# Turning raw x instead of normalised rows, with a halved first weight piece

**Profile.** One profiled execution on the slowest core, in us unless ns is written; L12 is line 12 of the kernel. 1 busy time (PEld: TensorE's weight loads), 2 busy tenths in 40 slices (PEclk: granted clock), 3 DMA queues, 4 the chain that ended last, 5 costly groups with the idle time before them and its releaser, 6 DMA issues.

```text
span 1225.2 us, 19277 instructions
## 1 busy us (share of the span) xinstructions
PE 1162.3 (95%) x8020; PEld 659.9 (54%) x8020; DVE 300.5 (25%) x776; ACT 261.2 (21%) x609; POOL 48.7 (4%) x51
## 2 busy tenths in 40 slices
PE   6998999999999999899989999999999999999898
PEld 3445557555555544444448855655555555544443
DVE  3455353111111111111128953411111111111111
ACT  2257420111111111111123661111111111111111
POOL 0000000020000000000002810000000000000000
PEclk9999999999999999999999999999999999999999
DMA  9893026999999999999999333599999999999996
GB/s 336 275 347 138 31 107 263 416 415 408 428 427 429 428 428 428 429 428 431 428 400 414 143 138 137 184 420 422 428 426 427 429 428 428 428 428 428 428 428 263
DMA packets 54595, 436.57 MB, mean 356 GB/s; under 512 B 16273, under 2 KB 16625, under 8 KB 29969
## 3 DMA queue, kind: packets, MB, share of 16 engines
q1 hardware_dynamic: 53296, 434.10, 85.7%
q10 hardware_dynamic: 576, 1.05, 0.2%
q0 software_dynamic: 672, 0.71, 0.2%
HBM read 434.79 MB, written 1.05 MB: 356 GB/s over the span
## 4 chain that ended last, share of the span: by engine, by line
PE 75%; DMA 20%; ACT 2%; DVE 1%; issue 1%; SPq 0%; ACTq 0%; DVEq 0%
PE psum L666 28%; DMA ring<-in_moe_w_up 19%; PE psum L697 13%; PE psum L708 8%; PE psum L462 6%; PE psum L543 5%; PE psum L482 2%; PE psum L653 2%; PE psum L588 2%; PE psum L676 2%; DMA ring<-in_diff_w_in 1%; PE psum L372 1%; PE psum L610 1%; PE psum L389 1%; PE psum L528 1%
## 5 line engine op out<-in xcount | busy, mean ns | idle before, releaser
L666 PE MATMUL psum<-ring,scratch 128*64 128x256 f32 x4096 | 476.5, 381 | 22.4 <-DMA ring<-in_moe_w_gate 13.7
L666 PEld LDWEIGHTS psum<-ring,scratch 128*64 128x64 f32 x4096 | 285.4, 137 | 192.1 <-issue 52.7
L697 PE MATMUL psum<-ring,scratch 128*64 128x512 f32 x1024 | 231.4, 593 | 9.7 <-DMA ring<-in_moe_w_down 8.1
L1442 DVE TENSOR_TENSOR scratch<-scratch,psum 128x256 f32<-128x256 f32 x64 | 38.5, 602 | 514.0 <-ACT scratch L1013 514.0
L697 PEld LDWEIGHTS psum<-ring,scratch 128*64 128x64 f32 x1024 | 73.0, 137 | 131.5 <-issue 122.0
L1024 ACT ACTIVATE scratch<-psum 64x512 f32<-64x512 f32 x128 | 75.7, 592 | 312.7 <-PE psum L697 311.2
L708 PE MATMUL psum<-scratch,router_w 128*128 128x512 f32 x256 | 118.4, 605 | 2.8 <-ACT scratch L1024 2.8
L462 PE MATMUL psum<-ring,hT 128*128 128x512 f32 x192 | 86.8, 604 | 0.9 <-DMA ring<-in_diff_w_in 0.9
L1017 ACT ACTIVATE scratch<-psum 128x256 f32<-128x256 f32 x64 | 24.6, 384 | 261.4 <-PE psum L676 261.4
L708 PEld LDWEIGHTS psum<-scratch,router_w 128*128 128x128 f32 x256 | 46.0, 189 | 62.0 <-issue 62.0
L1013 ACT ACTIVATE scratch<-psum 128x256 f32<-128x256 f32 x64 | 24.6, 384 | 189.2 <-PE psum L666 189.2
(11 more groups left out here) (187 smaller groups left out, 646.2 us busy)
## 6 DMA issues: line engine op xcount, KB each, us to landing
ring<-in_moe_w_gate SPq DMA_DIRECT2D x64, 2048.0 KB, 26.5
ring<-in_moe_w_up SPq DMA_DIRECT2D x64, 2048.0 KB, 27.8
ring<-in_moe_w_down SPq DMA_DIRECT2D x64, 2048.0 KB, 28.3
ring<-in_diff_w_in SPq DMA_DIRECT2D x6, 2048.0 KB, 19.6
ring<-in_conv_w_in SPq DMA_DIRECT2D x4, 2048.0 KB, 31.2
ring<-in_diff_w_out SPq DMA_DIRECT2D x2, 2048.0 KB, 16.1
ring<-in_conv_w_out SPq DMA_DIRECT2D x2, 2048.0 KB, 21.2
x<-in_x SPq DMA_DIRECT2D x2, 512.0 KB, 4.8
```

The costliest lines, as they stand in the source:

```text
L666: mm = pe.matmul(psum[hf * SLOTS:(hf + 1) * SLOTS, bank, col:col + 256], rows_in[:, c, :], w[:, c, hf * 256:(hf + 1) * 256], start=(c == 0 ...
L697: mm = pe.matmul(psum[hf * SLOTS:(hf + 1) * SLOTS, 5, :], moe["hidT"][:, f, :], w[:, f, hf * 512:(hf + 1) * 512], start=(f == 0), stop=(f ...
L1442: V.tensor_tensor(moe["hid"].rearrange("q c k -> q k c"), moe["silu"].rearrange("q (k c) -> q k c", c=FC), psum[:, bank, 256:512].rearrang ...
```

**Starting point.**

- median of 3 runs: 1222.57 us
- the profiled execution: 1227.01 us, span 1225.2 us
- TensorE (PE) busy: 1162.3 us, 95%
- VectorE (DVE), ScalarE (ACT), GpSimd (POOL) busy: 300.5, 261.2, 48.7 us
- moved: 436.57 MB, mean 356 GB/s
- chain that ended last: PE 75%, DMA 20%, ACT 2%, DVE 1%, issue 1%
- PE waits for expert weights (three sources): 13.7, 8.7 and 8.1 us
- PE waits for the first normalised rows: 9.0 us, once

**Computes.**

```python
def rms_norm(x, g, eps=EPS):
    xf = x.astype(jnp.float32)
    y = xf * lax.rsqrt(jnp.mean(xf * xf, axis=-1, keepdims=True) + eps)
    return (y * g.astype(jnp.float32)).astype(x.dtype)

# layer 0: x += diff_attention(rms_norm(x, attn_norm))
    qkv = h @ w_in                        # 1024 x 3072, then q and k: rms_norm per head, rotary
    a = p[:, :, 0] - lam * p[:, :, 1]     # two softmaxes per head, block-causal mask
    o = rms_norm(o, subln_g) * (1.0 - lambda_init);  return o.reshape(B, S, D) @ w_out
# layer 1: x += conformer_conv(rms_norm(x, conv_norm)): w_in 1024 x 2048, GLU, 31 taps,
#          layer norm, silu, w_out 1024 x 1024
# after each: x += hier_moe(rms_norm(x, ffn_norm[i]))
    g_prob = jax.nn.softmax(t @ w_rg + b_rg);  g_p, g_idx = lax.top_k(g_prob, 1)   # 4 groups
    e_all = einsum('nd,gde->nge', t, w_re) + b_re      # 8 experts in each group
    e_top, e_idx = lax.top_k(e_logits, 2)              # two experts of the chosen group
    for e in range(32):                                # all weights are read: 3 x 2 MB each
        hid = jax.nn.silu(t @ w_gate[e]) * (t @ w_up[e])
        y = y + combine[:, e:e + 1] * (hid @ w_down[e])
```

**Change tried.** Attention and both expert phases turn raw x; 1/rms is applied when q, k, v are evicted and when the logits are read, and ScalarE makes the scaled rows `h` of the expert phases. The weights of attention and router change their row order to fit (`(c p)` for `(p c)`), and the router weights are multiplied by the ffn gain on VectorE, during the projections, with a second, differently ordered copy of that gain. The attention's gain comes as eight rows and is turned on TensorE. The first weight piece comes in two halves, one before and one behind the second tile of x. The zeroing matmuls go; the first `combine` starts its banks itself. The convolution's rows are turned ahead of its parameters, which lie in another place. The sync engine awaits the stores instead of ScalarE. Filler matmuls (`keep_awake`) change in number.

```diff
-PARAM_DMAS = 2 * 7
+PARAM_DMAS = 2 * 8
...
-        conv["rows"] = h[:, 1, 0:4, :]
+        conv["rows"] = scratch[:, SCRATCH - BANK:].rearrange("q (a b) -> q a b", a=4)
... sync engine
-            for t in range(NT):
-                sp.dma_start(x[:, t, :], x_in[0, t * P:(t + 1) * P, :]).then_inc(x_loaded[t], 16)
-            sp.dma_start(norm_gain[:, 0, :], p["attn_norm"].rearrange("o (q c) -> q (o c)", c=KC)).then_inc(
+            sp.dma_start(x[:, 0, :], x_in[0, 0:P, :]).then_inc(x_loaded[0], 16)
+            sp.dma_start(att["junk"][0:KC, :], p["attn_norm"].rearrange("o (c q) -> (o c) q", c=KC)).then_inc(
                 first_gain_loaded, 16)
-            load(ATT_BASE, columns(w, IN_ORDER[0]))
+            def chunks(n):
+                return w[:, n * 512:(n + 1) * 512].rearrange("(c p) f -> p c f", c=KC)
+            first = ring[ATT_BASE][:].rearrange("q (c f) -> q c f", c=KC)
+            sp.dma_start(first[:, 0:4], chunks(IN_ORDER[0])[:, 0:4]).then_inc(first_half_loaded, 16)
+            sp.dma_start(x[:, 1, :], x_in[0, P:T, :]).then_inc(x_loaded[1], 16)
+            sp.dma_start(first[:, 4:KC], chunks(IN_ORDER[0])[:, 4:KC]).then_inc(arrived[ATT_BASE], 16)
...
+                sp.dma_start(norm_gain[:, 4 + l, :], p["ffn_norm"][l].rearrange("(c q) -> q c", c=KC),
+                             allow_slow_non_contiguous=True).then_inc(params_loaded, 16)
                 sp.dma_start(router_w[:, l, :, 0:GROUPS], p["router_group_w"][l].rearrange(
-                    "(q c) g -> q c g", c=KC)).then_inc(params_loaded, 16)
+                    "(c q) g -> q c g", c=KC)).then_inc(params_loaded, 16)
...
             load_moe(1)
+            sp.wait_ge(out_stored, 16 * NT * 2)
... TensorE
+            def turn_x(ph, t):
+                if ph == 0:
+                    pe.wait_ge(x_loaded[t], 16)
+                for half in range(2):
+                    if ph > 0:
+                        pe.wait_ge(x_ready[ph], 2 * t + half + 1)
+                    for j in range(4):
+                        mm = pe.transpose(psum[:, 4 + 2 * t + half, j * P:(j + 1) * P],
+                                          x[:, t, (4 * half + j) * P:(4 * half + j + 1) * P], ident)
+                    mm.then_inc(rows_turned[ph], 1)
... attention
-                turn_rows(0)
+                turn_x(0, 0)
+                pe.wait_ge(first_gain_loaded, 16)
+                pe.transpose(psum[:, 3, 0:KC], att["junk"][0:KC, :], ident[0:KC, 0:KC]).then_inc(first_gain_turned, 1)
...
                     for c in range(KC):
+                        if n == 0 and c == KC // 2:
+                            turn_x(0, 1)
+                            has_arrived(pe, ATT_BASE)
... attention's output product
                     for c in pieces:
+                        if (half, t, c) == (1, 1, 2):
+                            turn_x(1, 0)
... convolution
-                keep_awake(4)
+                turn_rows(2)
                 pe.wait_ge(conv_params_loaded, 16 * (5 + STEPS))
...
                 mm.then_inc(C["params_turned"], 1)
-                keep_awake(3)
-                turn_rows(2)
-                keep_awake(2, 3)
+                keep_awake(1, 3)
... its output product: turn_x(3, 0) in the same place
... experts
-                turn_rows(2 * l + 1, first_tile)
-                start_from_zero((2,))
-                logits(1)
-                start_from_zero((3,))
-                keep_awake(6)
+                logits(0, 0)
+                turn_x(ph, 1)
+                logits(0, 1)
+                for half in range(2):
+                    logits(1, half)
+                keep_awake(11)
...
-                keep_awake(3)
+                keep_awake(2)
+                pe.wait_ge(rows_ready[ph], 2)
                 pe.wait_ge(m["sel"], 1)
... ScalarE, norm and eviction of q, k, v
+                    if ph % 2 == 1:
+                        act.wait_ge(rstd_ready[ph], t + 1)
+                        nc.scalar.activation(h[:, t].rearrange("q c k -> q k c"),
+                                             x[:, t, :].rearrange("q (k c) -> q k c", c=KC), ACT.Copy,
+                                             scale=st["rstd"][:, t:t + 1]).then_inc(rows_ready[ph], 1)
...
-                    nc.scalar.activation(dst, psum[:, n % 2, :], ACT.Copy).then_inc(A["qkv_out"], 1)
+                    if n < 2:
+                        act.wait_ge(rstd_ready[0], n + 1)
+                    nc.scalar.activation(dst, psum[:, n % 2, :], ACT.Copy,
+                                         scale=st["rstd"][:, n % 2:n % 2 + 1]).then_inc(A["qkv_out"], 1)
...
-            act.wait_ge(out_stored, 16 * NT * 2)
... VectorE, residual add ahead of experts
-                    if t == 1:
-                        turned_in(ph, 0)
-                    normalise(ph, t)
-                    if t == 0:
-                        V.memset(zero, 0.0).then_inc(M[ph // 2]["zero"], 1)
-                turned_in(ph, 1)
+                    for half in range(2):
+                        dve.wait_ge(rows_turned[ph], 2 * t + half + 1)
+                        V.tensor_copy(hT[:, 4 * half:4 * half + 4, t * P:(t + 1) * P],
+                                      psum[:, 4 + 2 * t + half, :].rearrange("q (a b) -> q a b", a=4)).then_inc(
+                            hT_ready[ph], 1)
+                    dve.wait_ge(rms_ready, NT * ph + t + 1)
+                    V.reciprocal(st["rstd"][:, t:t + 1], st["rms"][:, t:t + 1]).then_inc(rstd_ready[ph], 1)
... VectorE, in the loop over the twelve projection products
+                    if n == 7:
+                        dve.wait_ge(params_loaded, 16 * PARAM_DMAS)
+                        for l in range(2):
+                            link(V.tensor_tensor(router_w[:, l], router_w[:, l],
+                                                 wide(norm_gain[:, 4 + l, :], 2, [P, KC, CHOICES]), ALU.mult))
... VectorE, logits
-                link(V.tensor_tensor(lg, psum[:, 5, 0:128].rearrange("q (a b) -> q a b", a=2)[:, :, 0:CHOICES],
-                                     wide(router_b[:, l, :], 1, [P, NT, CHOICES]), ALU.add))
+                for t in range(NT):
+                    ins = V.scalar_tensor_tensor(out=lg[:, t, :], in0=psum[:, 5, 64 * t:64 * t + CHOICES],
+                                                 scalar=st["rstd"][:, t:t + 1], in1=router_b[:, l, :], op0=ALU.mult,
+                                                 op1=ALU.add)
+                link(ins)
```

More of the change, by code:

```diff
@@ L112, in build @@
         con = sb("con", [P, C_END])
-        norm_gain = sb("norm_gain", [P, 4, KC])
+        norm_gain = sb("norm_gain", [P, 6, KC])
         router_w = sb("router_w", [P, 2, KC, GROUPS + EXPERTS])
@@ L182, in build @@
         moe["combT"] = [router_w[:, l].rearrange("q c e -> q (c e)")[:, 0:T] for l in range(2)]
-        zero = moe["xw"].rearrange("q a b c -> q (a b c)")[:, 0:BANK]
         ovf = carve([("wg", KC, P), ("wu", KC, P), ("wd", D), ("silu", T), ("hid", T)])
@@ L216, in build @@
         hT_ready = [sem(f"hT_ready_{n}") for n in PHASES]
-        hT_other = [sem(f"hT_other_{n}") for n in PHASES]
+        hT_other = {2: sem("hT_other_conv")}
+        rstd_ready = {ph: sem(f"rstd_{PHASES[ph]}") for ph in (0, 1, 3)}
         first_gain_loaded = sem("first_gain_loaded")
+        first_gain_turned = sem("first_gain_turned")
+        first_half_loaded = sem("first_half_loaded")
         gains_loaded = sem("gains_loaded")
@@ L231, in build @@
             "xw", "silu", "hid", "hid_turned", "hidT", "comb_turned", "combT", "outs",
-            "combined", "zero", "ov_loaded", "ov_freed", "ov_gu", "ov_silu", "ov_hid",
+            "combined", "ov_loaded", "ov_freed", "ov_gu", "ov_silu", "ov_hid",
             "ov_added")} for l in range(2)]
@@ L318, in _ @@
             for n in range(1, 6):
-                load(ATT_BASE + n, columns(w, IN_ORDER[n]))
+                load(ATT_BASE + n, chunks(IN_ORDER[n]))
             sp.dma_start(att["subln"], p["diff_subln"][0].partition_broadcast(P)).then_inc(lambda_params_loaded, 16)
@@ L335, in _ @@
                     sp.dma_start(router_w[:, l, :, at:at + PER_GROUP], p["router_expert_w"][l, g].rearrange(
-                        "(q c) e -> q c e", c=KC)).then_inc(params_loaded, 16)
+                        "(c q) e -> q c e", c=KC)).then_inc(params_loaded, 16)
                 sp.dma_start(router_b[:, l, 0:GROUPS], p["router_group_b"][l].partition_broadcast(P)).then_inc(
@@ L354, in _, with turn_rows @@
         def _(pe):
-            def turn_rows(ph, between=None):
+            def turn_rows(ph):
                 for r in range(4):
                     t, half = r // 2, r % 2
-                    if r == 2 and between:
-                        between()
                     if half == 0:
@@ L452, in attention @@
                     if n < 2:
-                        all_turned(0, n)
-                    if n % 2 == 0:
+                        pe.wait_ge(hT_ready[0], n + 1)
+                    if n == 0:
```

(82 more changed lines are left out.)

**Forecast.** TensorE sets the pace outside the expert loops and alternates with the weight stream inside, so time removed earlier moves the rest. 1222.6 - 3.5 - 5.2 = 1213.9, called 1213.5 us, between 1208.5 and 1218.5.

**After the run.** Change in run time: -0.7%.

The changed kernel takes 1215.5 us, median of five runs (1213.42 to 1216.94), against 1222.57 us for five runs of the kernel before on the same chip (1221.66 to 1225.95). The ratio is 0.993, interval 0.9913 to 0.9947: 0.7% faster.

The account below looks back on a forecast made before the run.

Parts of the forecast that it names:

- The two expert entries: From the end of the output product to the end of the logits: 2.8 us less 0.2 at each, 5.2 us for both.
- Two conditions: At the expert entries: the zeroing matmuls (1.88 and 1.02 us) go, and 1/rms comes off the path to tile 1's turns.
- The start: Up to the first weight product's eviction: first products at about 9 us instead of 13.55, 3.5 us gained.
- raw x and the half piece: At the start: raw x turned and half the first piece behind one tile of x, together 3.5 us gained.
- The convolution's entry: Parameter turns trade places with row turns: zero gain, with up to 2 us lost if TensorE falls to the lower clock.
- The clock risk: At the convolution's entry: TensorE, without its filler matmuls, may fall to the lower clock, up to 2 us lost.
- The awaited stores: At the kernel's end, the change of the engine that awaits the stores: zero.
- The way to the slower side: VectorE waits for all router parameters amid the projections; a stall of 15 us or more would give about 1229 us.

**Why the prediction was right.**

It forecast 1213.5 us (1208.5 to 1218.5), faster; the kernel takes 1215.5. The main cause of the measured gain is that work was taken off the path at places where TensorE, not the weight stream, sets the pace: above all the two expert entries (8.4 us up to the first gathers in the traces, 1.8 of them by the clock) and the start (3.2 us). The expert loops gave little back: from the first gathers to the last combine the first loop took 449.6 and 448.6 us in two traces of the kernel before and 448.2 to 449.2 in five with the change, the second 446.1 in both and 446.1 to 448.1.

- **The two expert entries: right in mechanism, the largest gain, and undersized.** The forecast was 5.2 us for both. From the turns of tile 0 to the choice of experts an entry went from 13.9 to 10.7 us, 3.2 and 3.1 us. Two conditions had to go together, which the forecast listed but did not separate. With the zeroing matmuls alone taken out of the kernel before, the first entry took 13.92 us as before and the kernel's time stayed (ratio 0.9995), since TensorE then waited 1.70 and 1.39 us for transposed input behind normalised rows. With 3.0 us of filler put back into the changed kernel, each entry grew by 2.3 us and the kernel took 1221.15 us, 5.7 more (4.6 of it at the entries). Raw x removed the wait, and so made TensorE's own work count.
- **A term that the forecast did not have: the clock at the first expert entry.** In both traces of the kernel before, TensorE waited 1.34 us for the choice of experts, worked for 3 us and then ran at a granted clock of 0.50 (1.2 GHz), at which its six filler matmuls ahead of the gathers took 2.9 us. In the changed kernel, with more fillers ahead of the choice and fewer behind it, the wait is 0.23 us and the clock stayed at 1.00; the stretch from the choice to the gathers fell from 5.8 to 3.95 us. That the fillers did it is not shown, as their number was not changed alone: at the second entry the kernel before waited 1.28 us in the same place and kept its clock. The Trainium skill, page TensorE: Matmul & The Clock Gate, section The HAM clock gate, says that the clock has these two levels alone and falls back when the engine idles; the trace agrees on the levels, 0.50 and 1.00, and shows the fall at one of these two entries.
- **The start: about the size forecast, 3.5 us.** The end of attention came at 160.6 to 161.1 us (mean 160.9) in the four traces that have the whole change at the start and at 162.6 to 164.9 (mean 164.1) in the three that have the old one, 3.2 us on average. The size is rough: the three with the old start differ by 2.2 us among themselves, since their first sixteen weight matmuls took 8.97, 9.21 and 7.14 us. The forecast put the gain on raw x and the half piece together. With the first piece whole again, attention ended at 162.5 us, 1.6 of the gain gone, and the kernel took 1218.03 us. What raw x alone brings at the start is not settled.
- **The convolution's entry: forecast zero, with up to 2 us lost; this is the step that failed.** From the last combine of the first experts to the second expert entry the kernel before took 120.1 us in both traces, the changed kernel 117.7, and the four traces with its order 118.8 on average (117.7 to 120.3), a gain of 1.3 us. The clock risk did come: at the row turns or behind them each of the four shows the lower level, 0.50 to 0.56 over its slowest two microseconds. But the forecast missed that TensorE can stand idle behind the expert loop, for 3.4 us in the changed kernel and 1.70 us, nine instructions later, in the kernel before. With the row turns next, most of the 3.4 us falls together with the time in which the rows are made. With fillers and parameter turns next, at the lower clock, the same kernel took 1221.36 us, and the way from the last combine to the convolution's first product 18.6 us instead of 11.8. The old order is not slow by itself: in the kernel before without its zeroing the idle time did not appear, and that way took 10.9 us with the old order. So the gain here hangs on where the idle time falls, and why it moves stays open.
- **The awaited stores: right that the engine that waits is worth nothing.** With ScalarE waiting again the kernel took 1215.34 us. Yet the end behind the last combine grew from 7.0 to 8.7 us in the changed kernel, 1.6 us on average over all traces, a loss that the forecast lacks and whose cause stays open.
- **The way to the slower side did not come about.** It was a stall of 15 us in attention, while VectorE waits for the router's parameters. VectorE reached that wait at 76.3 us and did not stand still; all parameters had been issued by 63.9 us. The issues of the router weights that were feared to hold the queue longer held it 13.2 us, where they had held it 13.4.

The stretches sum to 3.2 + 5.0 + 3.4 + 1.3 - 1.6 = 11.3 us (start, both entries through to the gathers, convolution's entry, end), less some 0.5 us in the expert loops, and the medians differ by 7.1 us in the first comparison and by 8.7 us in the one with 27 runs of the kernel before (1224.04 against 1215.34 with ScalarE waiting). The traced runs explain part of the rest: those of the kernel before took 1227.01 and 1226.21 us, 4.4 and 3.0 above the medians of the runs beside them, and that of the changed kernel 1213.42, 2.1 below. Which of the stretches was longer in the traced runs than in a middling one isn't known. So the forecast total came close although its terms for the entries and the convolution were too small and the loss at the end was missing: the number is in part luck, the mechanism at the entries is not.

**What to carry to other kernels.**

Work that stands in another engine's shadow costs nothing until the shadow is shortened, and then most of it counts (2.3 of 3.0 us here); take both out together, and test each alone before crediting either. Where TensorE must wait a microsecond or two, try fillers ahead of the wait for as long as it lasts: the kernel that has them kept its clock here, though they were not tested alone. Behind a long hardware loop put work that has to wait for other engines anyway, as the first instructions there may come late. And trace a kernel more than once before a difference of 2 us in one stretch is credited to an edit.

**What the runs showed of the hardware.**

- **The spread of a kernel's runs follows the granted clock.** Of 27 runs of the kernel before, the two with a mean clock of 0.999 took 1218.85 and 1220.71 us and the two with 0.992 took 1229.42 and 1229.13; a line through all falls 1.3 us for each 0.001. The Trainium skill, page TensorE: Matmul & The Clock Gate, section The HAM clock gate, says that the number of slow matmuls varies between runs of one kernel; the traces agree, as the first sixteen weight matmuls took 8.97, 9.21 and 7.14 us in three traces with the same start, against 7.03 for sixteen later ones.
- **Idle time without a cause behind a loop moves with the code.** It is 3.4 to 3.5 us as the first thing behind the last combine in the kernels with the change, 1.7 us nine instructions later in both traces of the kernel before, and absent when only the zeroing was taken out of that kernel (one trace). The Trainium skill, page Runtime: NRT & Kernel Launch, section Instruction fetch mechanics, says that a taken branch to a page of instructions that isn't loaded stalls the engine for the fetch. That would fit; no run here shows what the engine waited for.
- **The slowest of the four last stores lands later with the change,** 3.6 to 4.0 us after its issue in five traces against 2.5 to 2.9 in the three without it, whichever engine waits for it (4.0 and 3.9 us).
